# First hybrid layer: modulation and normalised input handled in two channel halves

### What does this kernel compute?

```python
mod   = (silu(c)     @ ada_w + ada_b)      # 1024 -> 3072: shift, scale, gate
mod_c = silu(c_ctx)  @ ada_w + ada_b
h  = rms_norm(x,   norm_g) * (1 + scale)   + shift
hc = rms_norm(ctx, norm_g) * (1 + scale_c) + shift_c
u  = h @ w_in                              # (and the parts that need it of hc @ w_in)
```

### Which lines change?

The two tiles of `ada_w` that serve channels 0 to 511 (0 and 2) are loaded and used first, then the first projection tile, then the two for channels 512 to 1023 (1 and 3). Half 0 of `hT` (blocks 0 to 3) is transposed, scaled and projected ahead of half 1. The rows of tiles 1 and 3 stand between half blocks of the first projection tile, and the fourth of these half blocks stands behind the columns of half 1. Four PSUM banks hold partial sums meanwhile. The transposes of the later parameters follow the tile as before. The number of matmuls is the same.

```diff
-    for n in range(4):
+    for n in (0, 2):
         add_ada(n)
     for n, (a, b) in enumerate(((1536, 2048), (512, 1024), (1024, 1536), (0, 512), (2048, 2560), (2560, 2976), (2976, 3488))):
         add(("in", n), w["w_in"][0, :, a:b], KD, b - a)
-        if n in (4, 5):
-            add_ada(n)
+        for m in {0: (1, 3), 4: (4,), 5: (5,)}.get(n, ()):
+            add_ada(m)
...
-            s = {"uq": 2, "ukv": RING_2 + 1, "out_attention": RING_2, "out_recurrence": 1, "final_g": 2}.get(name, n % RING_1)
+            s = {"uq": 2, "ukv": RING_2 + 1, "out_attention": RING_2, "out_recurrence": 1, "final_g": 2}.get(name, (n if n < 5 else n + 1) % RING_1)
...
+            def turn_rows(ks):
+                for k in ks:
+                    pe.wait_ge(*turn(("hT", k)))
+                    b = bank_of(("hT", k))
+                    for t in range(4):
+                        ins = tr(b[:, P * t:P * t + P], xs[:, t, P * k:P * k + P], ident)
+                    ins.then_inc(*filling(("hT", k)))
+
+            def half_columns(h, part):
+                n = h + 2 * part
+                pe.wait_ge(*when_empty(("mod_row", n)))
+                if not part:
+                    pe.wait_ge(*turn(("mod", h), "long"))
+                b = bank_of(("mod", h))
+                for m in range(4):
+                    c = 8 * part + 2 * m
+                    ins = mm(b[:, c:c + 2], mod_rows[:, P * (4 * n + m):P * (4 * n + m) + P], C("row_sel", 2), start=True, stop=True)
+                if part:
+                    ins.then_inc(*filling(("mod", h)))
+
+            def project_half(wt, block, h):
+                kind, i, off, rows, toks = block
+                if not h:
+                    pe.wait_ge(*turn((kind, i)))
+                b = bank_of((kind, i))
+                for k in range(4 * h, 4 * h + 4):
+                    pe.wait_ge(S[("hT_even", "hT_odd")[k % 2]], k // 2 + 1)
+                    ins = mm(b[0:rows, 0:toks], wt[:, k, off:off + rows], hT[:, k, 0:toks], start=(k == 0), stop=(k == KD - 1))
+                if h:
+                    ins.then_inc(*filling((kind, i)))
             modulation_rows(0)
             pe.wait_ge(S["xs"], 4)
-            for k in range(KD):
-                pe.wait_ge(*turn(("hT", k)))
-                b = bank_of(("hT", k))
-                for t in range(4):
-                    ins = tr(b[:, P * t:P * t + P], xs[:, t, P * k:P * k + P], ident)
-                ins.then_inc(*filling(("hT", k)))
-            modulation_rows(1)
-            modulation_columns("mod", mod_rows, 0, range(4))
+            turn_rows(range(4))
+            half_columns(0, 0)
             modulation_rows(2)
-            modulation_columns("mod", mod_rows, 1, range(4))
-
             pe.wait_ge(S["params_1"], 16 * 13)
             pe.wait_ge(*turn("prm"))
             b = bank_of("prm")
             tr(b[:, 0:COLS_1["all"]], prow[0:COLS_1["all"], :], ident[0:COLS_1["all"], 0:COLS_1["all"]]).then_inc(*filling("prm"))
-            modulation_columns("mod", mod_rows, 2, range(4))
+            half_columns(0, 1)
+            turn_rows(range(4, 8))
+            wt = weights(("in", 0), KD, 512)
+            project_half(wt, PROJ[0][0], 0)
+            modulation_rows(1)
+            project_half(wt, PROJ[0][1], 0)
             modulation_rows(3)
-            modulation_columns("mod", mod_rows, 3, range(4))
+            project_half(wt, PROJ[0][2], 0)
+            half_columns(1, 0)
+            half_columns(1, 1)
+            project_half(wt, PROJ[0][3], 0)
+            for block in PROJ[0]:
+                project_half(wt, block, 1)
+            weights_done(PROJ[0][-1][0:2], name=("in", 0))
+            pe.wait_ge(S["params_2"], 16 * 24)
+            pe.wait_ge(*turn("prm2"))
+            b = bank_of("prm2")
+            at = 0
+            for l in range(DEPTH):
+                for j, rows in enumerate((COLS_2A["all"], COLS_2B["all"])):
+                    ins = tr(b[:, at:at + rows], prow2[0:rows, 2 * l + j, :], ident[0:rows, 0:rows])
+                    at += rows
+            ins.then_inc(*filling("prm2"))
...
-            for n in range(4):
+            for n in range(1, 4):
...
+            def even_rows(ks):
+                for k in ks:
+                    act.wait_ge(*when_full(("hT", k)))
+                    b = bank_of(("hT", k))
+                    A.activation(hT[:, k, :], b[:, :], ACT.Copy).then_inc(*emptying(("hT", k)))
+
+            def even_scaled(h):
+                act.wait_ge(S["mod_cols"], h + 1)
+                for k in range(4 * h, 4 * h + 4, 2):
+                    act.wait_ge(*when_empty(("hT", k)))
+                    for j in range(2):
+                        x = hT[:, k, SEQ * j:SEQ * j + SEQ]
+                        ins = A.activation(x, x, ACT.Identity, bias=small[:, 32 + 8 * j + k:33 + 8 * j + k], scale=small[:, 16 + 8 * j + k:17 + 8 * j + k])
+                    ins.then_inc(S["hT_even"], 1)
             take_row(0)
-            for k in range(0, KD, 2):
-                act.wait_ge(*when_full(("hT", k)))
-                b = bank_of(("hT", k))
-                A.activation(hT[:, k, :], b[:, :], ACT.Copy).then_inc(*emptying(("hT", k)))
+            even_rows((0, 2))
+            take_row(2)
+            even_scaled(0)
+            even_rows((4, 6))
             take_row(1)
-            take_row(2)
             take_row(3)
-            act.wait_ge(S["mod_cols"], 1)
-            for k in range(0, KD, 2):
-                act.wait_ge(*when_empty(("hT", k)))
-                for j in range(2):
-                    h = hT[:, k, SEQ * j:SEQ * j + SEQ]
-                    ins = A.activation(h, h, ACT.Identity, bias=small[:, 32 + 8 * j + k:33 + 8 * j + k], scale=small[:, 16 + 8 * j + k:17 + 8 * j + k])
-                ins.then_inc(S["hT_even"], 1)
+            even_scaled(1)
...
+            def odd_rows(ks):
+                for k in ks:
+                    vec.wait_ge(*when_full(("hT", k)))
+                    b = bank_of(("hT", k))
+                    TC(hT[:, k, :], b[:, :]).then_inc(*emptying(("hT", k)))
+            odd_rows((1, 3))
...
+            def odd_scaled(h):
+                k0 = 4 * h
+                vec.wait_ge(*when_full(("mod", h)))
+                b = bank_of(("mod", h))[:, 0:16].rearrange("p (m j) -> p j m", j=2)
                 for j in range(2):
-                    h = hT[:, k, SEQ * j:SEQ * j + SEQ]
-                    ins = TS(h, h, small[:, 16 + 8 * j + k:17 + 8 * j + k], small[:, 32 + 8 * j + k:33 + 8 * j + k], MUL, ADD)
-                ins.then_inc(S["hT_odd"], 1)
+                    TT(small[:, 32 + 8 * j + k0:36 + 8 * j + k0], b[:, j, 0:4], col("ada_b", 4, k0), ADD).then_inc(S["vec_step"], 1)
+                    vec.wait_ge(S["vec_step"], next(vec_steps))
+                    ins = TT(small[:, 16 + 8 * j + k0:20 + 8 * j + k0], b[:, j, 4:8], col("ada_b", 4, 8 + k0), ADD)
+                ins.then_inc(*emptying(("mod", h)))
+                vec.wait_ge(*when_empty(("mod", h)))
+                STT(out=small[:, 16 + k0:20 + k0], in0=small[:, 16 + k0:20 + k0], scalar=1.0, in1=col("norm_g", 4, k0), op0=ADD, op1=MUL).then_inc(S["vec_step"], 1)
+                vec.wait_ge(S["vec_step"], next(vec_steps))
+                STT(out=small[:, 24 + k0:28 + k0], in0=small[:, 24 + k0:28 + k0], scalar=1.0, in1=col("norm_g", 4, k0), op0=ADD, op1=MUL).then_inc(S["mod_cols"], 1)
+                vec.wait_ge(S["mod_cols"], h + 1)
+                for k in range(k0 + 1, k0 + 4, 2):
+                    vec.wait_ge(*when_empty(("hT", k)))
+                    for j in range(2):
+                        x = hT[:, k, SEQ * j:SEQ * j + SEQ]
+                        ins = TS(x, x, small[:, 16 + 8 * j + k:17 + 8 * j + k], small[:, 32 + 8 * j + k:33 + 8 * j + k], MUL, ADD)
+                    ins.then_inc(S["hT_odd"], 1)
+            odd_scaled(0)
+            odd_rows((5, 7))
+            odd_scaled(1)
```

More of the change, by code:

```diff
@@ L435, in build @@
         block = ctx.enter_context(nc.Block())
-        released = []
+        released = {}
         @block.tensor
@@ L452, in weights, with weights_done @@
                 return v.rearrange("p (k n) -> p k n", k=shape[0])
-            def weights_done(key=None, ins=None):
+            def weights_done(key=None, ins=None, name=None):
                 if ins is not None:
@@ L458, in weights_done @@
                     partly[0] += 1
-                released.append((bank_full[place[key][0]], place[key][1]) if ins is None else (S["weights_used"], partly[0]))
+                n = len(released) if name is None else index[name]
+                assert n not in released, n
+                released[n] = (bank_full[place[key][0]], place[key][1]) if ins is None else (S["weights_used"], partly[0])
             pe.wait_ge(S["first_consts"], 16)
@@ L498, in modulation_half @@
                     ins.then_inc(*filling(("mod_row", n)))
-                    weights_done(("mod_row", n))
+                    weights_done(("mod_row", n), name=("ada", n))
```

(6 more changed lines are left out.)

### What did one profiled run look like?

The page is one execution under the profiler, slowest core; times in us unless marked ns, Lnnn a source line. Parts: engine busy times, 40 slices in busy tenths (PEclk is TensorE's granted clock), DMA queues, the critical chain, the costliest instruction groups (busy, mean ns, idle before and its releaser), DMA issues.

```text
span 1156.9 us, 15811 instructions
## 1 busy us (share of the span) xinstructions
PE 1096.4 (95%) x6187; PEld 762.3 (66%) x6187; DVE 726.7 (63%) x1542; ACT 342.3 (30%) x796; POOL 102.1 (9%) x106
## 2 busy tenths in 40 slices
PE   5899999998887897999999999999999999999998
PEld 2354857766777485546468888744656478888743
DVE  2222224586998883797326666899687226666875
ACT  2212213675564142535111112220544121111200
POOL 0000100220030011161000000000350000000000
PEclk9799999998898897999999999999999999999999
DMA  9822342000003212733237454433642255443420
GB/s 355 293 73 73 133 146 78 1 1 1 2 2 102 92 26 69 282 113 115 73 104 234 156 163 166 165 115 109 218 146 74 73 190 162 158 146 146 145 109 36
DMA packets 96971, 140.07 MB, mean 121 GB/s; under 512 B 12255, under 2 KB 63106, under 8 KB 96770
## 3 DMA queue, kind: packets, MB, share of 16 engines
q1 hardware_dynamic: 96532, 138.94, 35.2%
q10 hardware_dynamic: 366, 0.13, 0.0%
HBM read 138.01 MB, written 1.05 MB: 120 GB/s over the span
## 4 chain that ended last, share of the span: by engine, by line
PE 82%; DVE 11%; ACT 2%; DMA 2%; issue 2%; SPq 0%; DVEq 0%; ACTq 0%
PE bank L1359 26%; PE bank L830 12%; PE bank L1374 11%; PE bank L1188 8%; PE bank L1179 2%; PE bank L486 2%; PE bank L479 2%; DMA ring<-in_ada_w 2%; PE bank L1049 1%; PE bank L1120 1%; PE bank L1222 1%; DVE ring L2222 1%; PE bank L496 1%; PE bank L625 1%; DVE ring L2186 1%
## 5 line engine op out<-in xcount | busy, mean ns | idle before, releaser
L1359 PE MATMUL bank<-work,ring 128*128 128x256 f32 x1024 | 222.7, 379 | 0.0
L1359 PEld LDWEIGHTS bank<-work,ring 128*128 128x128 f32 x1024 | 194.2, 190 | 26.2
L830 PE MATMUL bank<-work,ring 128*128 128x256 f32 (+1 forms) x432 | 141.3, 486 | 2.4 <-ACT work L1450 2.4
L1916 ACT ACTIVATE work<-work,prm 128x256 f32<-128x256 f32 x88 | 48.0, 593 | 252.3 <-DVE work L2802 225.8
L830 PEld LDWEIGHTS bank<-work,ring 128*128 128x128 f32 x432 | 82.9, 195 | 56.1 <-issue 49.4
L2794 DVE TENSOR_TENSOR work<-bank,turned 128x512 f32<-128x512 f32 x44 | 30.4, 691 | 87.7 <-PE bank L1359 87.6
L2909 POOL TENSOR_TENSOR small<-small,con 128x8 f32<-128x8 f32 (+4 forms) x23 | 32.5, 1417 | 585.2 <-DVE small L2596 279.7
L1359 PE MATMUL bank<-work 128*128 128x256 f32 x384 | 83.9, 379 | 0.0
L1359 PEld LDWEIGHTS bank<-work 128*128 128x128 f32 x384 | 73.0, 190 | 9.9
L2839 DVE SCALAR_TENSOR_TENSOR work<-work,prm 128x256 f32<-128x256 f32 x176 | 77.1, 480 | 1.6
L1188 PE MATMUL bank<-ring,work 128*128 128x512 f32 (+1 forms) x192 | 71.7, 527 | 0.0
(11 more groups left out here) (485 smaller groups left out, 1799.8 us busy)
## 6 DMA issues: line engine op xcount, KB each, us to landing
ring<-in_w_up SPq DMA_DIRECT2D x32, 1024.0 KB, 7.7
ring<-in_w_in SPq DMA_DIRECT2D x24, 1024.0 KB, 9.1
ring<-in_w_down SPq DMA_DIRECT2D x16, 1024.0 KB, 6.0
ring<-in_ada_w SPq DMA_DIRECT2D x12, 1024.0 KB, 11.2
work<-in_w_up SPq DMA_DIRECT2D x12, 1024.0 KB, 7.8
ring<-in_w_out SPq DMA_DIRECT2D x10, 1024.0 KB, 6.9
work<-in_w_in SPq DMA_DIRECT2D x4, 1024.0 KB, 9.3
work<-in_w_down SPq DMA_DIRECT2D x4, 1024.0 KB, 6.0
```

What stands on the lines that cost most here:

```text
L830: ins = mm(b[0:rows, 0:toks], wt[:, k, off:off + rows], hT[:, k, 0:toks], start=(k == 0), stop=(k == KD - 1))
L1359: ins = mm(b[:, SEQ * half:SEQ * half + SEQ], wt[:, KD * half + k, P * j:P * j + P], xnT[:, k, :], start=(k == 0), stop=(k == KD - 1))
L1916: ins = A.activation(cv[:, m % 2, half, :], hp[:, m % 2, half, 2:SEQ + 2], ACT.Identity, scale=k2(l, "conv2", 1, FB * half + m), bias=k2(l ...
```

### What were the times without the change?

| what | value |
|---|---|
| time, median of 3 runs | 1156.84 us (1149.68 to 1159.57) |
| profiled execution, its own time | 1158.68 us |
| its span, mean granted clock | 1156.9 us, 0.97 |
| PE busy | 1096.4 us (95%) |
| DVE busy | 726.7 us (63%) |
| ACT busy | 342.3 us (30%) |
| chain that ended last | PE 82%, DVE 11%, ACT 2%, DMA 2%, issue 2% |
| HBM read and written | 138.01 and 1.05 MB, mean 120 GB/s |

### Did it help?

About level: a run takes 0.47% less time than it did.

| | kernel before | changed kernel |
|---|---|---|
| median | 1155.74 us (20 runs, 1148.96 to 1159.75) | 1149.65 us (20 runs, 1143.26 to 1153.42) |
| ratio, 95% interval | | 0.9953 (0.9937 to 0.9969), 5.4 us less |
| the same kernel timed once more | 1155.99 us (23 runs) | 1152.49 us (12 runs), ratio 0.9967 (0.9945 to 0.9988), 3.8 us less |
| profiled span, mean granted clock | 1156.9 us, 0.97 | 1145.4 us, 0.979 |
| first projection tile ends | 63.1 us | 55.3 us |

The ratio is not the quotient of the two medians in the first row, which is 0.9947 or 6.1 us; the means of the 20 runs differ by 5.8 us, and both lie inside the interval.

What follows compares the result with a forecast made beforehand. A relay of weight DMA and PE bounds the first 63 us: 37.4 + 18.0 = 55.4 us against 63.2, 7.8 less, of which 7.3 kept. Forecast 1149.5 us, range 1144.5 to 1155.

Steps and rivals of the forecast that it cites:

- The relay: First 63 us: DMA brings a 2 MB weight tile per 5.7 us, then PE, copy, columns, DVE steps precede projection at 40.29.
- 18.0 us of work: All work from the last modulation tile's landing at 37.4 to the first projection tile's end, at 55.4 us.
- rows: Behind the last modulation tile's landing: modulation rows 3 at full clock, 1.9 us.
- half block of g: After rows 3, in the first projection tile: a half block of g on PE, 1.7 us.
- columns: After the first half block of g behind the landing: narrow modulation columns, 1.05 us twice.
- the next half block of g: Behind the columns, in the first projection tile: another half block of g, 1.7 us.
- wait: Before the second halves: PE waits about 0.4 us for DVE and ACT, 2.1 less the 1.7 of a half block.
- second halves: End of the first projection tile: half blocks on the second channel half, 3.4 + 3.4 + 1.7 + 1.7 us.
- both gaps and the half-clock stretch: In the head: PE idle for 2.03 and 2.35 us, first projection products at half pace until 44.5; all removed.
- The strongest way to the other side: Short products and gaps, 23 to 45 us, keep clock near 0.50: about 34 us behind 37.4, end near 71.8, time 1165 us.
- The reserve of half a microsecond for the columns: Whole kernel: 7.3 us kept of the 7.8, because a little clock may be lost in the narrow columns.
- nearly all of this should reach the end: Behind the first projection tile: PE's own products, no transfer up to 125 us, so nearly all 7.8 us reach the end.

### Why was the prediction right, and where one step of it was not?

The prediction was 1149.5 us with a range of 1144.5 to 1155; measured were 1149.65 us, a ratio of 0.9953 (0.9937 to 0.9969).

**The main cause.** The change shortens the head of the kernel, up to the end of the first projection tile, from 63.1 to 55.3 us, by two effects: useful half blocks fill the gaps in which TensorE waited for weights and for scaled rows, and TensorE, whose longest gap there is now 0.52 us (0.96 in a second profile), keeps its clock. The second effect was separated: the kernel before, with nothing but four unused products put into its two gaps, ended that tile at 58.7 us, 4.4 us earlier, although those products compute nothing that is used. The granted clock was 0.50 to 0.51 from 31.7 to 44.5 us in the kernel before and 1.00 in the filled one, and the products behind the landing of the last modulation tile took 4.6 us less. The two parts cannot simply be added, since the change closes the gaps with the very work that it moves. With the two channel halves but all four modulation tiles still ahead of the projection tile, two gaps of 2.3 and 2.4 us were left and the tile ended at 60.7 us; with the first of them filled by unused products it ended at 57.8, and with the full change at 55.3. The last 2.5 us are the order of the work alone, for both ran at full clock.

**The relay and where it ends.** The head is a relay from the landing of the last modulation tile to the end of the projection tile. Foretold was that the last modulation tile lands one tile later, at 37.4, and that 18.0 us of work lie behind it. It landed at 37.1, and 18.2 us followed. The terms hold one by one: rows 1.92, half block of g 1.8 (1.7 foretold), columns 1.7 (2.1 foretold), the next half block of g 2.0 (1.7 foretold), wait 0.40, second halves 10.4 (10.2 foretold). The last half block behind the columns covers the wait for DVE and ACT as foretold; with it put back ahead of them the wait was 2.24 us and the tile ended 3.5 us later, of which 1.8 came back when the wait was filled with unused products.

**The gaps and the clock.** Foretold was that both gaps and the half-clock stretch vanish, and they do. The strongest way to the other side, a clock that stays at half through short products and small gaps, did not occur (its price was summed a little low: 17.6 us of products at half pace are 35.2, and with the wait of 0.4 the tile would end near 73.0, not 71.8): four gaps of 0.4 to 0.5 us and the narrow columns left it at 1.00. The reserve of half a microsecond for the columns was not needed. The Trainium skill says in "TensorE: Matmul & The Clock Gate", Part 1, that the throttled state is the default and activity releases it; the unused products agree, since they held 1.00 where the kernel before had 0.50.

**The step that failed: "nearly all of this should reach the end".** The prediction kept 7.3 of 7.8 us and rested this on the chain behind the tile having no transfer in it. Measured were 5.4 us (3.6 to 7.3) and, when timed again, 3.8 us (1.4 to 6.4). The chain up to the recurrence kept its length exactly (the 160 products of the next tiles took 61.86 us in both), and from about 450 us on every profile took 698.5 us. Between the two, from about 125 us on, lies a stretch for which the prediction had no term. It is mostly the recurrence with the attention between its steps, and the granted clock there is 0.90 to 0.93 on the mean and moves. That middle took 391.0 and 396.5 us in two profiles of the same changed kernel, and 385 to 399 us over all kernels run here. There 2 to 4 us of the head's gain were lost, by the two timings. That the forecast time was met to 0.2 us nevertheless is partly luck: it was counted from a median of three runs, 1156.84 us, 1.1 us above the one of twenty, which offsets part of the loss.

**What the lost part goes with.** Within one kernel the time follows the mean granted clock: of the 20 runs of the changed kernel, the fastest (1143.26 us) had 0.983 and the slowest (1153.42 us) 0.975. An estimate of the clock that a kernel misses is its span times one less its mean clock. For the kernel before that is 29.3 us on the mean of 23 runs and 31.0 us on the mean of 31, of which about 7.0 fall in the head (63.6 us at 0.89, in its one profile), so that 22.3 and 24.0 us are missed elsewhere. The changed kernel, timed again beside the first of these, missed 27.0 us, none in the head: 4.7 us more than before, and it gained 3.8 us where its head gained 7.7. The kernel before with filled gaps missed 26.5 against 24.0 and gained 3.2 of 4.4 us. The halves with one gap filled missed 21.9 against 24.0 and gained 9.0 us with a head only 5.2 us shorter. The three other kernels with a shorter head missed 1.5 to 2.7 us more outside it than the kernel before, and gained 0.4 to 2.1 us less than their heads gave. So in both directions the distance to the head's gain goes with the clock granted outside the head.

**What stays open.** Why that clock comes out lower or higher isn't settled: whether an earlier head by itself costs clock in the middle, or only meets it at another point of its ups and downs. For a systematic cost speaks that in six of seven timings with a shorter head less was gained than the head gave, by 0.4 to 3.9 us, though of these six only the two of the changed kernel have intervals that exclude the head's gain. Against it speaks the kernel with the halves and one gap filled, whose 9.0 us (6.2 to 11.9) lie above its head's 5.2. Its interval overlaps that of the full change, so which of the two kernels is faster isn't shown either. None of the experiments acted on the middle alone.

### What carries over to other kernels?

When a stage waits for weights in a fixed order, load the tile whose product can be begun on half its inputs before the last of the small tiles, and spread its half blocks over the waits: here the last landing moved 5.4 us later and the stage still ended 7.8 us earlier. Count a gap of TensorE as idle time and also as slower work that may follow it, and to learn the second part put unused products into the gap. Do not take such a fall for certain: three of the four gaps of 2.0 to 2.4 us that began at full clock brought one. Where a later stage has a clock that moves by several microseconds from run to run, a gain of half a per cent at the head is read from the trace, and from many runs only roughly.

### What did the runs show of the hardware?

- Gaps of 2.03 us (kernel before) and 2.42 us (the two halves alone) lowered the granted clock to 0.50, but one of 2.32 us in the halves alone did not, nor did gaps of 1.61 us and less (one profile of each kernel). So the length of a gap alone doesn't decide here.
- The fall can come after the gap: with the fourth half block put back ahead of the columns, the clock was 1.00 over the 2.2 us of waiting and 0.61 over the 4.4 us of products behind it, which cost 1.7 us (12.28 against 10.59 us).
- Six kernels whose heads were shorter by 2.4 to 7.8 us left the last 698.5 us alike to 0.1 us, while the 385 to 399 us before them varied. The spread of the time of the kernel before, about 12 us between its fastest and its slowest of 31 runs (1149.25 to 1160.85), fits this stage in size.
